# Merge phase on 16 bit parts, norm roots by logarithm and exponential, second group's y multiplied on GpSimd

### What is the reference?

```python
y = y.reshape(b, L, SSM_INNER) * silu(z)
y = rms_norm(y.reshape(b, L, 2, 512), ssm_norm_w.reshape(2, 512))      # two groups
merged = sigmoid(ga) * (o_attn @ w_br_attn) + sigmoid(gs) * (y @ w_br_ssm)
mix = merged @ w_out
x = x + g1 * mix
h = rms_norm(x, norm2_w) * (1 + sc2) + sh2
x = x + g2 * peer(h, ...)        # 16384 experts, top 16 of 8 heads
out = rms_norm(x, norm_f_w)
```

### Which lines change?

Every operand of the merge's products is split into a 16 bit leading part (ScalarE) and a 16 bit rest (VectorE), scaled by powers of two that are found from the largest values, and each 32 bit product becomes three 16 bit ones (`triple`). The largest values of the three weight matrices are found in the projection phase by 20 more fetches of 512 KB and 20 more sweeps. `o` and the parts of y share the memory of x, so x is fetched at the end of the branch steps. The groups' norm weight goes into the scale of y's parts. `Norm` takes exp(-0.5 ln(v)) on ScalarE for root and reciprocal. GpSimd multiplies chunks 4 to 7 of y by their group's root.

```diff
 class Norm:
     def roots(self, act):
+        def root(i):
+            t0, n = self.splits[i]
+            r = self.rstd[:, t0:t0 + n]
+            act.wait_ge(self.logged, i + 1)
+            act.activation(r, r, ACT.Exp, scale=-0.5).then_inc(self.rooted, 1)
         for i, (t0, n) in enumerate(self.splits):
             act.wait_ge(self.summed, i + 1)
-            act.activation(self.rstd[:, t0:t0 + n], self.psum[:, i, 0:n], ACT.Sqrt,
+            act.activation(self.rstd[:, t0:t0 + n], self.psum[:, i, 0:n], ACT.Ln,
                            bias=self.s["const"][:, C_EPS:C_EPS + 1],
-                           scale=1.0 / (self.chunks * P)).then_inc(self.rooted, 1)
+                           scale=1.0 / (self.chunks * P)).then_inc(self.logged, 1)
+            if i > 0:
+                root(i - 1)
+        root(len(self.splits) - 1)
     def vector(self, dve):
-        for i, (t0, n) in enumerate(self.splits):
-            dve.wait_ge(self.rooted, i + 1)
-            r = self.rstd[:, t0:t0 + n]
-            dve.reciprocal(r, r).then_inc(self.scaled, 1)
-        dve.wait_ge(self.scaled, len(self.splits))
+        dve.wait_ge(self.rooted, len(self.splits))
...
 def project_phase(nc, a, s, sem):
                 for n in range(SWEPT):
+                    if n in w_at:
+                        load_weights(w_at.pop(n))
                     to_rows.load(pool, n, a["u"][n].rearrange("p k e -> p (k e)"))
...
+                def pass_weights(t, k):
+                    w_sweep.wait_loaded(dve, t, W_PASS, k)
...
+                    dve.tensor_reduce(out, w_sweep.buf[0], AX.X, ALU.max,
+                                      apply_absolute_value=True).then_inc(w_sweep.swept, 1)
...
 def merge_phase(nc, a, s, sem):
+        o = x_flat[:, 0:NA * T].rearrange("p (k t) -> p k t", t=T)
+        y16 = x_flat.bitcast(F16).rearrange("p (x k t) -> p x k t", x=2, t=T)
+        h16 = y[:, :, :].rearrange("p k t -> p (k t)").bitcast(F16).rearrange("p (x k t) -> p x k t", x=2, t=T)
...
             @block.gpsimd
                     to_rows.load(pool, n, a["u"][SWEPT + n].rearrange("p k e -> p (k e)"))
+                    if n == PASS - 1:
+                        pool.wait_ge(group[1].rooted, NS)
+                        for k in range(HALF_C, KC):
+                            pool.tensor_tensor(y[:, k, :], y[:, k, :], rstds[1], ALU.mult).then_inc(y_normed_2, 1)
...
             @block.sync
-                sp.dma_start(x[:, :, :], a["x"]).then_inc(x_back, 16)
...
+                for n in range(1, STEPS_ALL):
+                    load_w(n)
+                    if 1 <= n < KC - 1:
+                        load_gates(n + 1)
+                    if n == KC:
+                        sp.wait_ge(br_done, KC * NS)
+                        for k in range(KC):
+                            sp.dma_start(x[:, k, :], a["x"][:, k, :]).then_inc(x_back, 16)
...
             @block.tensor
                 group[0].tensor(pe)
+                scales.turn(pe, 0)
                 group[1].tensor(pe)
-                pe.wait_ge(o_in, 16)
+                scales.spread_out(pe, 0)
+                pe.wait_ge(o_split, NA)
+                for m in range(KC):
+                    pe.wait_ge(w_split, m + 1)
...
-                                pe.matmul(ps[:, j, 0:n], wa[:, u, k, :], o[:, k, t0:t0 + n],
-                                          start=(k == 0), stop=(k == NA - 1))
+                        triple(pe, ps[:, j, 0:n], lambda x: wa16[:, m % 2, x, k, :], lambda z: o16[:, z, k, t0:t0 + n],
+                               k == 0, k == NA - 1)
...
+                    if m == 0:
+                        pe.wait_ge(group[1].rooted, NS)
+                        for k in range(KC):
+                            pe.wait_ge(y_split, k + 1)
+                            for j in range(NS):
+                                ssm(m, j, k)
...
             @block.scalar
                 group[0].squares(act)
                 group[1].squares(act)
                 group[0].roots(act)
+                act.wait_ge(scales.ready, 1)
+                for k in range(NA):
+                    scaled(o16[:, 0, k, :], o[:, k, :], scales.value[:, S_O:S_O + 1]).then_inc(o_hi, 1)
+                lead_w(0)
                 group[1].roots(act)
                 to_rows.begin(act)
+                act.wait_ge(o_split, NA)
+                for k in range(KC):
+                    if k < HALF_C:
+                        act.wait_ge(y_normed, k + 1)
+                    else:
+                        act.wait_ge(y_normed_2, k - HALF_C + 1)
+                    scaled(y16[:, 0, k, :], y[:, k, :], norm_scale[:, k:k + 1]).then_inc(y_hi, 1)
...
             @block.vector
+                dve.wait_ge(o_in, 16)
+                link.link(dve.tensor_reduce(tops[:, S_O:S_O + 1], x_flat[:, 0:NA * T], AX.X, ALU.max,
+                                            apply_absolute_value=True))
+                dve.sem_inc(scales.found, 1)
+                scales.powers(dve, link.link, 0)
+                scales.take(dve, link.link, 0)
+                dve.sem_inc(scales.ready, 1)
...
+                for k in range(NA):
+                    dve.wait_ge(o_hi, k + 1)
+                    rest(o16[:, 1, k, :], o[:, k, :], v_[:, S_O:S_O + 1], o16[:, 0, k, :]).then_inc(o_split, 1)
+                group[0].vector(dve)
+                for k in range(HALF_C):
+                    normalize(k)
+                rest_w(0)
+                for k in range(KC):
+                    rest_y(k)
...
```

More of the change, by code:

```diff
@@ L81 @@
 V_LATE = NK - V_STEPS - V_TAIL - V_MERGE
+W_PASS = 5
+WEIGHT_SWEEPS = 4 * W_PASS
 CH_Q, CH_K, CH_Z, CH_X, CH_G = 0, 4, 8, 16, 28
@@ L430, with __init__ @@
 class Scales:
-    ROWS, N = 32, 3
-    def __init__(self, nc, sb, sem, s, psum):
-        self.s, self.ps = s, psum
+    ROWS = 32
+    def __init__(self, nc, sb, sem, s, psum, count=3):
+        self.s, self.ps, self.N = s, psum, count
         self.tops = sb("tops", [P, self.ROWS])
@@ L657, in _, with load_weights @@
             def _(pool):
+                def load_weights(x):
+                    t, k = x // W_PASS, x % W_PASS
+                    if k == 0:
+                        src = a["w_attn"][2 * t:2 * t + 2].rearrange("m p k e -> p m (k e)")
+                        to = w_sweep.buf[0].rearrange("p (m c) -> p m c", m=2)
+                    else:
+                        of = a["w_ssm"] if k < 3 else a["w_out"]
+                        src = of[2 * t + (k - 1) % 2].rearrange("p k e -> p (k e)")
+                        to = w_sweep.buf[0]
+                    if x:
+                        pool.wait_ge(w_sweep.swept, x)
+                    pool.dma_start(to, src).then_inc(w_sweep.loaded[0], 16)
+                w_at = {W_FIRST: 0}
+                for x in range(WEIGHT_SWEEPS - 1):
+                    after = [k for k, w in W_AFTER.items() if w == x % W_PASS][0]
+                    w_at[W_FIRST + x // W_PASS * PASS + after + sweep.ring + 1] = x + 1
                 for n in range(SWEPT):
+                    if n in w_at:
+                        load_weights(w_at.pop(n))
                     to_rows.load(pool, n, a["u"][n].rearrange("p k e -> p (k e)"))
+                for x in sorted(w_at.values()):
+                    load_weights(x)
                 pool.wait_ge(sweep.swept, SWEPT)
@@ L908, in convolve, with passing, turn @@
                     dve.tensor_copy(out[:, 1:, :], raw_s[:, :, LS:LS + CW - 1]).then_inc(convolved, 1)
-                def passing(swept, *ks):
+                def pass_weights(t, k):
+                    w_sweep.wait_loaded(dve, t, W_PASS, k)
+                    if k == 0:
+                        out = s["w_tops"][:, t:t + 1] if isinstance(t, int) else s["w_tops"][:, bass.ds(t, 1)]
+                    else:
+                        n = t * 2 + (4 + (k - 1) % 2 + (k - 1) // 2 * KC)
+                        out = s["w_tops"][:, n:n + 1] if isinstance(t, int) else s["w_tops"][:, bass.ds(n, 1)]
+                    dve.tensor_reduce(out, w_sweep.buf[0], AX.X, ALU.max,
+                                      apply_absolute_value=True).then_inc(w_sweep.swept, 1)
+                def passing(swept, *ks, weights=None):
                     for k in ks:
                         sweep.vector(dve, swept, PASS, k)
-                def turn(i, work=None, swept=None):
+                        if weights is not None and k in W_AFTER:
+                            pass_weights(weights, W_AFTER[k])
+                def turn(i, work=None, swept=None, weights=None):
                     set_unit(i)
@@ L925, in turn @@
                     if swept is not None:
-                        passing(swept, 4, 5)
+                        passing(swept, 4, 5, weights=weights)
                     take_scales(i + 1)
@@ L983, in rest_wv @@
                          wv16[:, 0, 2 * x:2 * x + 2, :], wv_split)
-                passing(last, *range(PASS // 2))
+                passing(last, *range(PASS // 2), weights=n)
```

(166 more changed lines are left out.)

165 lines of the change are left out of this document (76 added, 89 removed).

### What did one profiled run look like?

The page is one execution under the profiler, slowest core; times in us unless marked ns, Lnnn a source line. Parts: engine busy times, 40 slices in busy tenths (PEclk is TensorE's granted clock), DMA queues, the critical chain, the costliest instruction groups (busy, mean ns, idle before and its releaser), DMA issues. The chain is left out here.

```text
span 4442.7 us, 67600 instructions
## 1 busy us (share of the span) xinstructions
PE 4222.2 (95%) x24296; PEld 2485.5 (56%) x24296; DVE 3163.1 (71%) x5613; ACT 1422.5 (32%) x1948; POOL 986.9 (22%) x1022
## 2 busy tenths in 40 slices
PE   6999998999988899899999999999999999999997
PEld 2666664444465566566555556555654555555554
DVE  4347335455586544556889989888967988998897
ACT  3333432333321212321334444444442222222221
POOL 0000003322200011100142322222213333333331
PEclk8999998999997899999999999999999999999999
DMA  5762665555354677644487777778788888888883
GB/s 224 241 204 102 218 224 180 154 151 157 108 171 134 259 281 278 246 144 145 163 286 265 280 282 266 290 259 306 264 291 302 301 298 296 294 301 293 287 300 114
DMA packets 422568, 1039.36 MB, mean 234 GB/s; under 512 B 38514, under 2 KB 209138, under 8 KB 413746
## 3 DMA queue, kind: packets, MB, share of 16 engines
q0 software_dynamic: 112896, 396.43, 27.0%
q1 hardware_dynamic: 251986, 403.51, 26.4%
q10 hardware_dynamic: 57440, 236.35, 13.9%
HBM read 809.89 MB, written 226.27 MB: 233 GB/s over the span
## 5 line engine op out<-in xcount | busy, mean ns | idle before, releaser
L486 PE MATMUL dot_ps<-h_parts,u_parts 128*128 128x416 f16 x6144 | 1113.7, 340 | 4.8 <-ACT gelu L2773 4.8
L486 PEld LDWEIGHTS dot_ps<-h_parts,u_parts 128*128 128x128 f16 x6144 | 594.2, 98 | 458.4 <-issue 9.2
L486 PE MATMUL totals_ps<-act_parts,v_parts 128*128 128x416 f16 x3072 | 545.7, 340 | 10.5 <-DVE h L3441 8.2
L499 PE MATMUL in_ps<-h_parts_in,in_parts 128*128 128x384 f16 (+1 forms) x3168 | 515.2, 319 | 4.5 <-DVE in_parts L876 4.5
L486 PE MATMUL totals_ps<-onehot_space,u_parts 128*128 128x416 f16 x2304 | 448.2, 340 | 4.5 <-DVEq L3528 4.5
L486 PEld LDWEIGHTS totals_ps<-act_parts,v_parts 128*128 128x128 f16 x3072 | 301.1, 98 | 251.4 <-DVE h L3441 8.6
L3550 POOL DMA_INDIRECT rows_in<-in_v,row_v x204 | 303.6, 1488 | 505.6 <-DVE h L3450 492.8
L499 PEld LDWEIGHTS in_ps<-h_parts_in,in_parts 128*128 128x128 f16 x3168 | 310.8, 98 | 171.0 <-DVE in_parts L876 4.6
L2671 POOL DMA_INDIRECT u_rows_in<-tmp_u_rows,row_u x192 | 249.5, 1299 | 565.0 <-DVE row_dot L3035 535.1
L2773 ACT ACTIVATE gelu<-dot_ps,units 128x416 f32<-128x416 f32 x256 | 155.3, 607 | 617.4 <-PE dot_ps L486 588.4
L486 PEld LDWEIGHTS totals_ps<-onehot_space,u_parts 128*128 128x128 f16 x2304 | 225.8, 98 | 185.2 <-DVEq L3527 4.9
(11 more groups left out here) (430 smaller groups left out, 6468.6 us busy)
## 6 DMA issues: line engine op xcount, KB each, us to landing
u_chunks<-in_u SPq DMA_DIRECT2D x128, 512.0 KB
tmp_g<-gelu ACTq DMA_DIRECT2D x128, 416.0 KB
tmp_w<-h ACTq DMA_DIRECT2D x26, 2048.0 KB, 9.5
onehot_space<-tmp_g SPq DMA_DIRECT2D x32, 1664.0 KB, 12.8
tmp_u_rows<-proj_rows ACTq DMA_DIRECT2D x64, 512.0 KB, 5.4
attend_v_sweep<-in_v ACTq DMA_DIRECT2D x64, 512.0 KB, 4.1
merge_sweep<-in_u POOLq DMA_DIRECT2D x64, 512.0 KB, 9.3
tmp_u_rows<-merge_rows ACTq DMA_DIRECT2D x64, 512.0 KB, 5.9
```

Of the source, the lines that this page charges most:

```text
L486: mm = pe.matmul(bank, left(x), right(y), start=first and x == 0 and y == 0, stop=last and x == 1)
L499: mm = pe.matmul(bank(q), left(x), right(y, t0, n), start=first is not None and x == 0 and y == 0, stop=last is not None and x == 1)
```

### How fast was the old version?

| | |
|---|---|
| median of 3 runs | 4447.1 us (4441.1 to 4447.29) |
| span of the profiled execution | 4442.7 us (no other time is recorded for that execution) |
| TensorE busy | 4222.2 us, 95% |
| VectorE busy | 3163.1 us, 71% |
| ScalarE busy | 1422.5 us, 32% |
| GpSimd busy | 986.9 us, 22% |
| DMA | 1039.36 MB, mean 234 GB/s |

### Faster or slower?

Change in run time: +0.32%.

| | before | after |
|---|---|---|
| median | 4447.1 us (5 runs, 4441.1 to 4450.48) | 4457.9 us (5 runs, 4455.42 to 4468.75) |
| ratio after / before | | 1.0032, 95% interval 1.0021 to 1.0043 |
| profiled execution: time, span | no time recorded, span 4442.7 us | 4460.98 us, span 4459.3 us |
| TensorE busy | 4222.2 us | 4174.9 us |
| VectorE busy | 3163.1 us | 3216.0 us |

The kernel is slower, by 10.8 us (0.2%) in the medians and 0.3% in the ratio of all runs. The groups of instructions of the kernel after that answer to the earlier trace rows are these (busy, mean ns, idle time before, releaser). The products alone went from 319.0 us of busy TensorE (127.9 for the output product, 126.8 and 64.3 for the two branches) to 255.8, but the transposes between them, which waited 3.3 us before (first line, kernel before), now wait 53.4 us.

The account below looks back on a forecast made before the run. The prediction took TensorE to bound the merge, with DMA taking over in the output stage. Its terms, 38 + 16 + 10 - 9 - 2 = 53 us, gave 4394 us, range 4375 to 4420 us.

Parts of the forecast that it names:

- Three 16 bit products for one of 32 bit save 178 ns: Merge products: each of 480 falls from 666 to 488 ns, 85 us in all if nothing else ends last.
- The branch steps gain 38 us: Merge branch stage: 36 products a step take off 6.4 us, 5.5 counted, so 38 us over seven steps.
- The output steps gain 16 us, bounded by DMA at 132 us: Merge output stage: DMA takes over, 48 MB at 362 GB/s take 132 us, gaining 16 and not TensorE's 34 us.
- The first step loses 9 us: Start of the merge: bound, scales and parts precede the first product, some 16 us later; step's end 9 us later.
- The norms save 10 us: Twelve reciprocals become logarithm and exponential: 6 us saved at the last norm, 2 us at each of two others.
- The weight sweeps in the projection cost 2 us: Projection: twenty weight sweeps have room on VectorE but raise DMA, 2 us lost.
- The prediction's rival: Merge and projection: turned rows' fetches and stores come too late, TensorE waits; start costs 15 us more, 4460 us; slower 0.03.
- the prediction's 362: DMA limit in GB/s that a share of 1 would be, from 293 / 0.81, used for the output stage.

### Why was the prediction wrong?

The forecast was 4394 us, 53 us less; the change (products of the merge on 16 bit parts, norm roots by logarithm and exponential) made the kernel 10.8 us slower by the medians, 64 us away. **The main cause is the order in which the fetches of the merge are issued.** With three orders changed and no work changed, the same 16 bit merge took 4400.07 us, 58 us less than the changed kernel and 1.0% less than the kernel before (ratio 0.9899, 0.9883 to 0.9916). Alone, fetching the next weights ahead of the gates took 23 us off; with x fetched in portions behind the weights as well it was 31 us; with the chunks of u ahead of the chunks of v and of the query weights too, 58 us. By the marks in the traces that last kernel gained 39 us in the seven branch steps after the first and 15 us in the output steps, against 38 and 16 us in the forecast: the gains were there, and the order of issue kept them from showing.

Point by point:

- **Three 16 bit products for one of 32 bit save 178 ns.** Roughly right, high in size. All 480 products were 319.0 us of busy TensorE before, 255.8 us after, and 247.8 us in the kernel with the three orders changed: 132 to 148 ns each, 63 to 71 us and not 85.
- **The branch steps gain 38 us.** This step failed, and it is the main one. The prediction took a step to be TensorE's own time, with DMA below its limit at 330 GB/s, and so TensorE to be the bound. The stage gained 7.3 us. The prediction had compared bytes with the rate and never asked when a fetch is issued and who waits for it. SyncE's program has the gates' fetch, which waits for the end of a step, ahead of the next weights, for which there is only one buffer; the fetch was issued some 20 us later than it could be. ScalarE then waited 37.4 us for weights, held back its copies of turned rows, and TensorE waited 18.0 us for those. With the two fetches turned round the branch stage was 174.6 us and not 198.1.
- **The output steps gain 16 us, bounded by DMA at 132 us.** This step failed too: they lost 6.2 us. The size of the floor fits: with all three orders changed the products took 133 us at 357 GB/s and a share of 0.96, and ScalarE waited 76.8 us for stores. That DMA is the bound even there was not tested by a run with fewer bytes. But the changed kernel was at 0.84 and 315 GB/s and took 154 us: it wasn't at the floor. TensorE lost 15.3 us in one wait behind ScalarE, which waited for weights fetched behind the block of x, and 15.1 us in waits for chunks of u, which GpSimd issues behind a wait for the end of the step. This order on GpSimd is in the kernel before too, where TensorE waited 0.7 us for chunks in the output steps: with steps of 18.5 us the chunks came in time, with 15.5 us of work for TensorE a step they don't.
- **The first step loses 9 us.** It lost 11.6 us, and the first branch product came 21 us later behind the first sum of squares (41.3 and not 20.2 us) where 16 were forecast. Mis-sized here: GpSimd took 14.64 us for four multiplies that VectorE does in 4.89, and VectorE's rests of the first weights took 2.97 and 3.50 us beside it, 0.74 and 1.28 us without. With VectorE multiplying, the first product came 4.6 us earlier and the time stayed at 4458.6 us; with the scales spread ahead of the second group's sums it came 7 us earlier, and the time stayed at 4457.9 us. In both, TensorE waited 26 us and not 18 for ScalarE in the branch steps.
- **The norms save 10 us.** About 8 us by the marks: 5.4 us at the end, 1.8 us behind the output steps, 0.7 us before the projection. Before, the last norm's root and reciprocals took from 4421.1 to 4428.6 us; after, logarithm and exponential take from 4441.7 to 4445.2 us. ScalarE's table load, 1.28 us, which stood between squares and root, is out of that chain; at the start of the merge it stands ahead of the first squares and costs 1.3 us there, a term that the forecast left out.
- **The weight sweeps in the projection cost 2 us.** They cost nothing: the projection is 0.2 us shorter, at 213 and not 195 GB/s.
- **Not in the sum.** The attention and the state space phase behind it come out 10 us longer in the trace, at a granted clock of 0.91 and 0.93 where it was 0.93 and 0.97 (900 to 1000 and 1000 to 1100 us). In the seven traces with the change, the changed kernel's and six of kernels close to it, the last product with the cached v ran at 1215.1 to 1218.5 us, 1212.8 us in the one trace of the kernel before. From there to the first sum of squares every one of the seven took 3.3 to 3.7 us longer; 1.3 us of that are the table load, and the granted clock from 1200 to 1300 us was 0.90 in all seven and 0.93 before. Whether the change has a part in the rest stays open: no run separated it.

The prediction's rival, fetches and stores that come too late in every step with TensorE waiting on them, came closest, at 3% odds: TensorE did wait on late transfers. Its price, 4460 us, was near the measured one by luck; it blamed the limit of the DMA, where the order of issue made them late, and it had the waits in the projection too, which got no longer.

### What carries over to other kernels?

When a stage gets shorter, list every fetch in it with its issuing engine, the wait that stands ahead of it in that engine's program, and the time until its reader needs it: a late fetch that the old step length hid becomes a wait in the new one. Comparing bytes with bandwidth gives only a floor; here the DMA had 16% of its share free while TensorE waited for it. Put a fetch whose buffer comes free early ahead of one that waits for the end of a step, and don't put a wait for DMA ahead of other work on an engine on which the bottleneck depends.

### What did the runs show of the hardware?

- A GpSimd multiply of 128x1088 took 3.66 us (14.64 / 4), VectorE's 1.22 us (4.89 / 4), a ratio of 3.0. The Trainium skill, GPSIMD Engine Reference, "Elementwise — side-by-side cycle accounting", has 4497 against 2293 ns for an addition of 2048 columns, 1.96 times. Here it is more, with VectorE at work beside it, and the measurement decides: with the scales spread earlier, GpSimd's four took 12.69 us, 3.17 us each.
- While GpSimd multiplied, VectorE operations with two SBUF tensors in were slower: 2.97 us and not 0.74, 3.50 and not 1.28. Of the eight rests of y the longest took 3.57 us, and half of them 1.34 us; GpSimd's multiplies ended at 1526.5 us, the rests at 1535.3 us. With VectorE multiplying the eight took 1.27 us each (10.18 / 8).
- The output steps with all orders changed moved 357 GB/s at a share of 0.96, where 293 / 0.81 had given a limit of 362. The Trainium skill, DMA: Bandwidth & Descriptors, "Where 436 GB/s comes from", gives about 358 GB/s as the limit of HBM for one core. The mean of this stretch agrees, but others lie above it: 33 us in the kernel with both SyncE orders changed reached 375 GB/s at a share of 1.00, and 30 us at the start of the merge in the kernel before 412 GB/s at 1.04. So it is no cap in these traces, and neither is the prediction's 362.
- A wait costs TensorE more than its length: behind the 6.75 us wait twelve products took 3.25 us and not 2.11, with a granted clock of 0.62, so in part at the lower of its two levels (1.2 and 2.4 GHz); and the granted clock of the branch steps was 0.93 with the waits for ScalarE, 0.97 without them and 0.99 without those for chunks.
